# Six raw slots for the expert units, blocks of 48 slots, and the square roots' table loaded one stage earlier

**Trace summary.** The page is one execution under the profiler, slowest core; times in us unless marked ns, Lnnn a source line. Parts: engine busy times, 40 slices in busy tenths (PEclk is TensorE's granted clock), DMA queues, the critical chain, the costliest instruction groups (busy, mean ns, idle before and its releaser), DMA issues.

```text
span 2658.5 us, 34150 instructions
## 1 busy us (share of the span) xinstructions
PE 2448.1 (92%) x13044; PEld 2069.1 (78%) x13044; DVE 1399.6 (53%) x1620; ACT 1136.6 (43%) x1396; POOL 341.3 (13%) x190
## 2 busy tenths in 40 slices
PE   8789599786999999998999789999999998999998
PEld 7567498766889999997688678888887667788886
DVE  3345566635899999998321532263222554433333
ACT  3444555332677777776223322212223662322222
POOL 0000011000545555552100000000000000000000
PEclk9899799987999999999999999999998899999999
DMA  6200000120799999997432023333330004233230
GB/s 223 80 32 33 1 1 1 45 87 0 289 367 382 378 375 380 383 380 288 143 111 80 1 95 95 95 96 102 100 99 0 1 5 139 88 99 102 92 102 33
DMA packets 145193, 359.01 MB, mean 135 GB/s; under 512 B 6620, under 2 KB 82524, under 8 KB 128448
## 3 DMA queue, kind: packets, MB, share of 16 engines
q1 hardware_dynamic: 142736, 346.64, 36.5%
q0 software_dynamic: 2352, 10.89, 1.2%
HBM read 337.57 MB, written 19.93 MB: 134 GB/s over the span
## 4 chain that ended last, share of the span: by engine, by line
PE 81%; DVE 7%; issue 4%; ACT 3%; DMA 3%; POOLq 0%; ACTq 0%; POOL 0%; DVEq 0%; SPq 0%
PE PS L332 23%; PE PS L1885 11%; PE PS L349 9%; PE PS L2721 7%; PE PS L2736 7%; PE PS L1871 6%; PE PS L1256 4%; PE PS L2518 2%; PE PS L2535 2%; PE PS L2559 1%; PE PS L1729 1%; DMA raw<-in_w_down 1%; DVE wlo L256 1%; ACT whi L249 1%; PE PS L837 1%
## 5 line engine op out<-in xcount | busy, mean ns | idle before, releaser
L256 DVE TENSOR_TENSOR wlo<-raw,whi 128x2048 fp32r<-128x2048 f32 x246 | 600.5, 2442 | 631.3 <-ACT whi L249 631.0
L249 ACT ACTIVATE whi<-raw 128x2048 fp32r<-128x2048 f32 x246 | 470.6, 1913 | 518.6 <-PE PS L332 170.1
L332 PE MATMUL PS<-act_hi,whi 128*128 128x512 f32 x688 | 268.9, 391 | 2.8 <-DVEq L2845 2.0
L332 PE MATMUL PS<-act_lo,whi 128*128 128x512 f32 x688 | 268.4, 390 | 0.0
L332 PE MATMUL PS<-act_hi,wlo 128*128 128x512 f32 x688 | 268.2, 390 | 0.0
L1849 POOL TENSOR_TENSOR st_lo<-sorted_h,st_hi 128x512 fp32r<-128x512 f32 x64 | 190.0, 2969 | 11.6 <-POOL st_hi L1846 11.6
L1885 PE MATMUL PS<-whi,st_hi 128*128 128x256 f32 x520 | 153.1, 294 | 7.1 <-POOL st_lo L1849 6.9
L256 DVE TENSOR_TENSOR wlo_x<-raw,whi_x 128x2048 fp32r<-128x2048 f32 x64 | 145.8, 2279 | 22.6 <-ACT whi_x L249 22.3
L332 PEld LDWEIGHTS PS<-act_hi,whi 128*128 128x128 f32 x688 | 129.5, 188 | 30.3 <-ACTq L2845 3.0
L332 PEld LDWEIGHTS PS<-act_hi,wlo 128*128 128x128 f32 x688 | 129.6, 188 | 27.2
L332 PEld LDWEIGHTS PS<-act_lo,whi 128*128 128x128 f32 x688 | 129.6, 188 | 26.7
(11 more groups left out here) (571 smaller groups left out, 5293.0 us busy)
## 6 DMA issues: line engine op xcount, KB each, us to landing
raw<-in_w_up SPq DMA_DIRECT2D x80, 1024.0 KB, 5.4
raw<-in_w_down SPq DMA_DIRECT2D x80, 1024.0 KB, 5.2
raw<-in_w_in SPq DMA_DIRECT2D x66, 1024.0 KB, 5.2
raw<-in_w_gate SPq DMA_DIRECT2D x64, 1024.0 KB, 5.7
y_sorted<-y_sb SPq DMA_DIRECT2D x64, 256.0 KB, 4.5
raw<-in_w_out SPq DMA_DIRECT2D x8, 1024.0 KB, 5.1
raw<-in_w_ml SPq DMA_DIRECT2D x4, 1024.0 KB, 7.8
raw<-in_w_sc SPq DMA_DIRECT2D x4, 1024.0 KB, 5.1
```

The source lines that it names most:

```text
L249: nc.scalar.activation(parts(u, wide)[0], raw[:, raw_slot(u), :], ACT.Copy).then_inc(hi_ready, 1)
L256: nc.vector.tensor_tensor(lo, raw[:, raw_slot(u), :], hi.bitcast(F32), ALU.subtract).then_inc(lo_ready, 1)
L332: last = nc.tensor.matmul(ps[:, m, :], a, b, start=(c == 0 and k == 0), stop=(c == KT - 1 and k == 2))
```

**Starting point.**

- time, median of 3: 2661.62 us (2658.12 to 2670.07)
- profiled execution: 2660.4 us
- its span: 2658.5 us
- mean granted clock of TensorE: 0.96
- busy TensorE: 2448.1 us (92%)
- busy VectorE: 1399.6 us (53%)
- busy ScalarE: 1136.6 us (43%)
- busy GpSimd: 341.3 us (13%)
- DMA: 359.01 MB, mean 135 GB/s

**Computes.**

```python
# four norms of the first block: heads of q and k, attention output, heads of the
# delta rule's q and k, delta rule's output
y = xf * lax.rsqrt(jnp.mean(xf * xf, axis=-1, keepdims=True) + EPS)   # or the sum

# the experts: a token goes to 2 of the 8 experts of its best group
gsel = jnp.argmax(group_logits, axis=-1)
top_val, top_idx = lax.top_k(in_group, TOP_K_IN_GROUP)
gates = gp * jax.nn.softmax(top_val, axis=-1)
...
xb = h_pad[tok]                                            # a block of an expert's tokens
hid = jax.nn.silu(xb @ w_gate[e]) * (xb @ w_up[e])         # 1024 x 256 each
return hid @ w_down[e]                                     # 256 x 1024
```

**Modification.**

- The expert units and the first two units after them go round six raw slots, the four of before and two more in other parts of SBUF; the two new ones are first filled once all engines have ended the sorting stage in front.
- `BLK` is 48 in place of 64: an expert's first block has 48 tokens, 48 rows are split, evacuated and stored, and the limit above which an expert needs extra blocks is 48. The loop that counts the extra blocks has more steps, and the table of extra blocks has room for 21 (`SLOTS // blk`) in place of 16.
- The table of square roots is loaded at the end of ScalarE's part of the stage in front of the q and k norms, of the attention output's norm and of the delta rule's output norm, and at the beginning of its part of the stage in front of the norms of the delta rule's q and k; the norms no longer load it.

```diff
-BLK = 64
+BLK = 48
+RING6 = 6
...
-    def raw_slot(u):
-        return u % RAW
...
+    raw_x = [at("raw_x0", o_m + 4 * KB, [P, UNIT]), at("raw_x1", o_w + 24 * KB, [P, UNIT])]
+    raw6_full = [sem(f"raw6_full{i}") for i in range(RING6)]
+
+    def slot_of(u, wide):
+        i = (u - wide_from["u"]) % RING6
+        if not wide:
+            return raw[:, u % RAW, :], raw_full[u % RAW]
+        return raw[:, (wide_from["u"] + i) % RAW, :] if i < RAW else raw_x[i - RAW][:, :], raw6_full[i]
+
+    def in_six(u):
+        return wide_from["u"] <= u < wide_from["u"] + 3 * NE + SPLIT
...
+    def load_unit(sp, u, u_reg, view, src, wide=False):
+
+        wide = wide or isinstance(u_reg, int) and in_six(u)
         if isinstance(u_reg, int):
-            if u_reg >= RAW:
-                sp.wait_ge(lo_ready, u_reg - RAW + 1)
+            back = RING6 if wide_from["u"] + RING6 <= u < wide_from["u"] + 3 * NE + RAW else RAW
+            first = wide_from["u"] + RAW <= u < wide_from["u"] + RING6
+            if first:
+                for name in done:
+                    sp.wait_ge(done[name], free_after["stage"])
+            elif u_reg >= back:
+                sp.wait_ge(lo_ready, u_reg - back + 1)
         else:
-            sp.wait_ge(lo_ready, u_reg - (RAW - 1))
+            sp.wait_ge(lo_ready, u_reg - ((RING6 if wide else RAW) - 1))
             pass_wait(sp, "sp")
-        dst = raw[:, raw_slot(u), :]
+        dst, full = slot_of(u, wide)
...
-        sp.dma_start(dst, src).then_inc(raw_full[raw_slot(u)], 16)
+        sp.dma_start(dst, src).then_inc(full, 16)
...
+    def roots_ahead(act, st):
+
+        nc.scalar.preload_act_table_set("sqrt_and_others")
...
     def normalise(...):
         def act_part(act, st):
-            if not loaded:
-                nc.scalar.preload_act_table_set("sqrt_and_others")
...
         dense("qkv", halves(w_in, 0, 6), "token", qkv_out, "act", pool_part=qkv_pool)
+        add_stage(act=roots_ahead)
...
-    o_tok = attention()
+    with together():
+        o_tok = attention()
+        add_stage(act=roots_ahead)
...
         def act_part(act, st):                       # to_tokens
+            roots_ahead(act, st)
             for u in range(3 * TT):
...
-    delta()
+    with together():
+        delta()
+        add_stage(act=roots_ahead)
...
         def act_part(act, st):                       # norm of the delta rule's output
-            nc.scalar.preload_act_table_set("sqrt_and_others")
             for i in range(4):
...
-            for m in range(2, T // blk):
+            for m in range(2, -(-T // blk)):
                 st.then(V.scalar_tensor_tensor(nov, cnt, float(m * blk), nov, ALU.is_gt, ALU.add))
```

More of the change, by code:

```diff
@@ L206, in build, with uses_of @@
         left = {"act": 0, "dve": 0}
-    def raw_slot(u):
-        return u % RAW
-    def load_unit(sp, u, u_reg, view, src):
-        if isinstance(u_reg, int):
-            if u_reg >= RAW:
-                sp.wait_ge(lo_ready, u_reg - RAW + 1)
+    raw_x = [at("raw_x0", o_m + 4 * KB, [P, UNIT]), at("raw_x1", o_w + 24 * KB, [P, UNIT])]
[7 more added lines that the diff above has]
+        return wide_from["u"] <= u < wide_from["u"] + 3 * NE + SPLIT
+    def uses_of(u):
+        if in_six(u):
+            return (u - wide_from["u"]) // RING6 + 1
+        return sum(v % RAW == u % RAW and not in_six(v) for v in range(u + 1))
+    def load_unit(sp, u, u_reg, view, src, wide=False):
+        wide = wide or isinstance(u_reg, int) and in_six(u)
+        if isinstance(u_reg, int):
+            back = RING6 if wide_from["u"] + RING6 <= u < wide_from["u"] + 3 * NE + RAW else RAW
[5 more added lines that the diff above has]
+                sp.wait_ge(lo_ready, u_reg - back + 1)
         else:
-            sp.wait_ge(lo_ready, u_reg - (RAW - 1))
+            sp.wait_ge(lo_ready, u_reg - ((RING6 if wide else RAW) - 1))
             pass_wait(sp, "sp")
-        dst = raw[:, raw_slot(u), :]
+        dst, full = slot_of(u, wide)
         if view:
             dst = dst.rearrange(view[0], **view[1])
-        sp.dma_start(dst, src).then_inc(raw_full[raw_slot(u)], 16)
-    TOTAL = {}
+        sp.dma_start(dst, src).then_inc(full, 16)
+    TOTAL, free_after = {}, {}
     WIDE = 3
@@ L247, in split_hi @@
             act.wait_ge(pe_unit, u_reg - (slots - 1))
-        act.wait_ge(raw_full[raw_slot(u)], uses * 16)
-        nc.scalar.activation(parts(u, wide)[0], raw[:, raw_slot(u), :], ACT.Copy).then_inc(hi_ready, 1)
+        src, full = slot_of(u, wide or isinstance(u_reg, int) and in_six(u))
+        act.wait_ge(full, (uses_of(u) if isinstance(u_reg, int) else uses) * 16)
+        nc.scalar.activation(parts(u, wide)[0], src, ACT.Copy).then_inc(hi_ready, 1)
     def split_lo(dve, u, u_reg, wide=False):
@@ L255, in split_lo @@
         hi, lo = parts(u, wide)
-        nc.vector.tensor_tensor(lo, raw[:, raw_slot(u), :], hi.bitcast(F32),
-                                ALU.subtract).then_inc(lo_ready, 1)
+        src = slot_of(u, wide or isinstance(u_reg, int) and in_six(u))[0]
+        nc.vector.tensor_tensor(lo, src, hi.bitcast(F32), ALU.subtract).then_inc(lo_ready, 1)
     group = []
+    def roots_ahead(act, st):
+        nc.scalar.preload_act_table_set("sqrt_and_others")
     def add_stage(**parts):
@@ L428, in transposes, with normalise @@
         add_stage(pe=pe_part, act=act_part, dve=dve_part)
-    def normalise(tag, src, dst, ss, inv, width, scratch, eps_scale=None, extra=1.0, loaded=False):
+    def normalise(tag, src, dst, ss, inv, width, scratch, eps_scale=None, extra=1.0):
         groups = src.shape[1]
@@ L761, in query_and_key_norms @@
         normalise("nq", heads64(q_tok), heads64(q_tok), stat_q[:, 0, :], stat_q[:, 1, :], DA, sq_a[:, 0, :], extra=DA ** -0.5)
-        normalise("nk", heads64(k_tok), heads64(k_tok), stat_q[:, 2, :], stat_q[:, 3, :], DA, sq_a[:, 1, :], loaded=True)
+        normalise("nk", heads64(k_tok), heads64(k_tok), stat_q[:, 2, :], stat_q[:, 3, :], DA, sq_a[:, 1, :])
     small_product("ab", ab_w, ab_wh, ab_wl, ab_rows, 16, ab[:, :, :], between=query_and_key_norms)
@@ L1094, in build @@
         normalise("ndq", heads128(dq_tok), heads128(dq_tok), stat_d[:, 0, :], stat_d[:, 1, :], DD, sq_d[:, :], eps_scale=1.0, extra=DD ** -0.5)
-        normalise("ndk", heads128(dk_tok), heads128(dk_tok), stat_d[:, 2, :], stat_d[:, 3, :], DD, sq_e[:, :], eps_scale=1.0, loaded=True)
+        normalise("ndk", heads128(dk_tok), heads128(dk_tok), stat_d[:, 2, :], stat_d[:, 3, :], DD, sq_e[:, :], eps_scale=1.0)
     dqT = at("dqT", o_b, [P, HD, T])
@@ L1740, in build @@
     sort_tokens()
+    free_after["stage"] = len(stages)
     st_hi = at("st_hi", o_a, [P, 2, KT, P], F32R)
@@ L1758, in experts @@
         Stream.n += 3 * NE
-        assert u0 % SPLIT == 0 and 3 * NE % WIDE == 0
+        assert u0 % SPLIT == 0 and 3 * NE % WIDE == 0 and 3 * NE % RING6 == 0 and 3 * BODY % RING6 == 0
         s_z, s_stat, s_silu, s_hid, s_tr, s_hh, s_hl = (local("ex_" + n) for n in ("z", "stat", "silu", "hid", "tr", "hh", "hl"))
@@ L1778, in unit @@
                 s = u0 + 3 * self.p - 1 + k
-                return s, self.q * (3 * BODY) + s, self.q * 3 + s // RAW + 1
+                return s, self.q * (3 * BODY) + s, None
             def ahead(self, k):
@@ L1785, in ahead @@
                 s = u0 + 3 * self.p - 1 + k + WIDE
-                return s, self.q * (3 * BODY) + s, self.q * 3 + s // RAW + 1
+                return s, self.q * (3 * BODY) + s, self.q * 2 + (s - u0) // RING6 + 1
             def had(self, n):
@@ L1816, in body @@
                     load_unit(sp, s, u, None, w[a.e].rearrange("(p c) n -> p (c n)", c=KT) if a.first
-                              else w[bass.ds(a.e, 1)].rearrange("o (p c) n -> p (o c n)", c=KT))
+                              else w[bass.ds(a.e, 1)].rearrange("o (p c) n -> p (o c n)", c=KT), wide=True)
                 if a.had(1):
@@ L1820, in body @@
                     load_unit(sp, s, u, ("p (j n) -> p j n", dict(j=2)), w_down[a.e - 1].rearrange("(j p) n -> p j n", p=P) if a.first
-                              else w_down[bass.ds(a.e - 1, 1)].rearrange("o (j p) n -> p (o j) n", p=P))
+                              else w_down[bass.ds(a.e - 1, 1)].rearrange("o (j p) n -> p (o j) n", p=P), wide=True)
                 if a.had(4):
@@ L2745, in ahead @@
                 return s + 2, u + 2, (s + 2) // RAW + 1
-            return s + 2, u + 2, c * 2 + (s + 2) // RAW + 1
+            return s + 2, u + 2, c * 2 + uses_of(s + 2)
         def act_part(act, st):
```

**Effect.** The kernel now needs 0.82% less time.

The changed kernel takes 2644.64 us (median of 4, 2640.29 to 2645.10) where the kernel before took 2660.80 us beside it: 16.2 us less by the medians, ratio 0.9918 with a 95% interval of 0.9892 to 0.9944. The profiled execution took 2644.24 us, its span is 2642.4 us, 16.1 us shorter than the span before.

A forecast was written before the change was run, and what follows sets the result against it. TensorE was taken to set the expert stage's pace, DMA engines right behind. Gains of about 4 us in the stage, 3 at its end and 5.1 from table loads made -12 us, 2649 us, 8 times in 10 between 2641 and 2661.

The forecast's parts named there:

- the table loads: Between a barrier and the norms' squares: four table loads of 1.28 us hide in the stage in front, 5.1 us gained.
- stalls within the expert stage: Expert stage: of its 12.5 us excess, about 4 us come back as loads gain on TensorE and run further ahead.
- at its end: End of expert stage: the last down product waits behind a late 7.43 us load; starting it earlier gains 3 us.
- That can't lower the 8.94 us: Expert stage: ring and blocks only remove stalls; the pace of 8.94 us an expert stays.
- The reason given for the blocks: Expert stage: 48 rows cut an expert's bytes from 3.41 to 3.34 MB, 8.92 to 8.75 us at 382 GB/s.
- The stalls: Expert stage: of the 12.5 us excess, about 4 us are regained within the stage and 3 at its end.
- The way to the other side: Expert stage: an expert draws over 48 tokens, extra blocks cost some 20 us each, two give about 2690; slower 0.10.

**Why the prediction was too small.**

The kernel was forecast at 2649 us, 12 us less than before: 5.1 us from the table loads, 4 us from stalls within the expert stage, 3 us at its end. It took 2644.64 us, 16.2 us less, inside the range of 2641 to 2661. But the forecast gain was 0.47% and the measured one is 0.82% (interval 0.56 to 1.08%): more was gained than the sum held. That the time still lies in the range is owed to the range's width; the largest single term of the gain had no place in the sum.

**Main cause of the measured gain.** An expert is three weight units of 1 MiB, which stream through the raw slots, and a block of tokens, which GpSimd splits. Blocks of 48 give GpSimd a quarter less to split per expert. That shortens the waits of VectorE behind GpSimd and so those of TensorE: an expert takes 8.82 us in place of 8.96, some 9 us over the 64. Six slots let the loads keep up with that pace. Together, without the table loads moved, they took the expert stage from 581.6 to 568.1 us and the kernel from 2667.09 to 2653.51 us (ratio 0.9947, interval 0.9925 to 0.9969). The moved table loads alone gave a ratio of 0.9982 (0.9968 to 0.9996).

**The table loads: right.** Four loads of 1.28 us were to leave the path, 5.1 us. Moved alone they gave 4.8 us by the ratio (1.1 to 8.5). At the attention output's norm ScalarE's first square came 3.74 us after its last split before (192.72 to 196.46) and comes 2.47 us after it now, 1.27 us less. At the norms of the delta rule's q and k the load stands in front of the copies of the stage before, while TensorE makes the first transposes, and costs nothing there either. The Trainium skill, "ScalarE: Activation LUTs", section "What ACT_TABLE_LOAD costs", gives about 1283 ns for the load, which the rows of 1.28 us bear out, and with a drain 2.66 us for a switch; the 1.27 us that left the path here show nothing of that second part.

**"That can't lower the 8.94 us": the step that failed.** The prediction said that the ring and the blocks can only remove stalls and leave the pace of an expert as it is. It took that pace for TensorE's own, because TensorE was busy for 564 of 572 us. But overlapping matmul records cover small gaps. In the chain of the steady stretch before, issue (time for which the profile shows no cause), ScalarE and VectorE had 5.6% of the path (3.3, 1.6 and 0.7%); after, issue has 0.2% and the rest is TensorE's. Not all of that share was to be had: 5.6% of an expert would be 0.5 us. VectorE was busy for 538 of those 572 us in the same row, and one of its three subtractions per expert took 2.8 us in place of 2.3, because it waited for GpSimd's (it ended 2.15 us after that one's end whenever it began). With blocks of 48 an expert takes 8.82 us, with four slots (8.83) as with six: 0.14 us for each of 64, 9 us, a term that the sum had at zero.

**The reason given for the blocks: wrong.** The prediction set 3.41 MB an expert at 382 GB/s, 8.92 us, against the pace of 8.94 us and read it as DMA engines at their limit, which fewer stored rows would relieve. With six slots and blocks of 64, storing only 48 rows left an expert at 8.96 us and the stage at 578.7 us, as with 64 rows (578.6). With six slots and blocks of 48, storing 64 rows left it at 8.82 us and 568.2 us, as with 48 (568.1), and there the DMA engines moved 389 GB/s. So 382 GB/s at a DMA share of 1.00 was not their limit; the rate was what TensorE used up.

**The stalls: the right kind, somewhat too large, and not independent of the blocks.** Beyond 64 experts at the pace that six slots give with either block (8.96 and 8.82 us), less the last down product (2.95 us), the stage had 11.1 us before (581.6 less 64 times 8.96 plus 2.95) and has 6.7 us now (568.2 less 64 times 8.82 plus 2.95): 4.4 us less, where 7 were forecast. The part within the stage came (3.9 us, forecast 4), that at its end hardly (0.5 us, forecast 3): between the transposes and the last down product TensorE stood idle for 5.1 us now (1224.7 to 1229.8) and 5.6 us before (1246.8 to 1252.4), since ScalarE and VectorE split two units of the next stage's weights ahead of it. The larger ring did let these loads start earlier, as forecast (the second 16 us earlier, counted from the first gate product), and they are in place now, but the second unit's high part (1.9 us) waits for the product in front, and its low part (2.3 us) and 1.0 us up to the first down matmul follow. Six slots alone, with blocks of 64, took 3.0 us from the stage. Blocks of 48 alone took only 6.3 of their 9 us. At the quicker pace four slots hold for long stretches (8.83 us an expert over 17 of them) but leave no slack: near the stage's end one turn of a slot (load 7.6 us, high part 1.9, low part 2.3 to 2.7) took 12 us, a unit every 3.0 us, and TensorE takes one every 2.94. There TensorE's weight load for the last down product waited 8.0 us, behind two such turns, a store of 7.2 us and a load of the next stage's weights of 8.7 us. That is why the two give 13.4 us together and 9.3 us as the sum of each alone.

**The way to the other side did not come:** HBM read is 337.57 MB in both profiles, so no extra block was run.

**What the profile of the whole change shows besides.** 1.4 us were gained ahead of any changed instruction (granted clock 1.00 in place of 0.93), and 1.6 and 1.8 us in two stages that ran at a granted clock of 1.00 in place of 0.96 and 0.95; 3.1 and 2.6 us were lost in two stages behind the experts that ran at a lower one. Whether the moved loads cause the gain in the two stages is open. Both kernels with the loads moved had them at 1.00, with a pause of TensorE ahead of the first of 10.8 us; of six kernels with the loads as before and a pause of 12.1 us, one had them at 1.00 and five had not. The gain timed with the moved loads alone (1.1 to 8.5 us) can't tell 5.1 from 8.5 us. The parts nearly cancel here. The sum of the two profiles: 5.1 (loads, as forecast) plus 13.3 (stage) plus 4.8 (the 1.4, 1.6 and 1.8 us) less 6.5 (behind the stage, the longer last down product included) is 16.7 us; the spans differ by 16.1.

**What to carry to other kernels.**

Before calling an engine's pace its own, follow the chain through one steady stretch: any share for other engines there says that the pace is not its own, however busy the engine looks. How much can go it does not say: here 5.6% of the chain, and 1.6% went. A ring needs at least (turn of a slot) over (time of a unit) slots, and the turn includes the engines that free the slot; when something quickens the consumer, reckon the ring anew, with a turn read from a trace of that ring. Judge a DMA limit by taking bytes away and adding them, not by the share of busy time.

**What the hardware showed that was not expected.**

- VectorE's subtraction of two SBUF tensors and GpSimd's take turns: issued behind GpSimd's, the 128x2048 subtraction ended 2.15 to 2.29 us after GpSimd's end whatever its own start, so its record (mostly 2.7 to 2.9 us) holds a wait; GpSimd's record (about 3 us for 48 and for 64 slots) holds one, too, for VectorE's first subtraction. Where VectorE had none under way, GpSimd's took 0.9 to 1.0 us for 48 slots and 1.3 us for 64.
- With six slots a load of 1 MiB takes about 7.6 us to land (the kernel after), with four 5.2 us (before) and 6.3 to 6.7 us (blocks of 48 alone), at 378 to 379 GB/s in all three: more loads under way lengthen each one and leave the rate.
- The stage of the short convolution takes 43.8 or 45.5 us in kernels whose instructions there are the same. In the slower one (before) the granted clock was 0.50, the 1.2 GHz level, until about 211 us, nearly 4 us into the stage, and 1.00 (2.4 GHz) from there on; in the quicker one (after) it was 0.50 until about 201.5 us, within the transposes ahead of the stage, and 1.00 from the stage's beginning. TensorE had stood idle in the norm for 12.1 us before and for 10.8 us after, and then made transposes for 3.6 and 3.3 us. The pause does not settle it alone: in a kernel with six slots, blocks of 64, 48 rows stored and the table loads as before it was 12.1 us, too, and the stage ran at 1.00 throughout. Single profiles of kernels differ by 1.4 to 3.1 us in such places, in both directions.
